# The last four experts of a mixture of experts as a program of their own, with rows and results summed in PSUM

## The chip, the cores and the metric

The kernel runs on one core of a Trainium2 chip. The time is the device time of one execution in microseconds. The kernel before was timed three times: 1445.76, 1450.27 and 1452.58 us, median 1450.27.

## The reference

Two blocks follow each other on 512 tokens of width 1024, all in float32. The first is attention with forget gates and a SwiGLU feed-forward part, the second a gated linear attention and a mixture of 64 experts. The change touches only the mixture and the norm behind it:

```python
hid = jax.nn.silu(xb @ w1[e]) * (xb @ w3[e])      # 1024 -> 256, for each token of expert e
ys = hid @ w2[e]                                  # 256 -> 1024
ys = ys * slot_gate[:, None]
out = jnp.zeros((n_tok + 1, dm)).at[slot_tok].add(ys)[:n_tok]
x = x + out
return rmsnorm(x, final_norm)
```

Each token goes to two experts. An expert has some 16 tokens of 512; w1, w3 and w2 of one expert are 1 MB each, so the mixture reads 192 MB of weights.

## The kernel before

The engines' programs are written by hand, in the order in which they run, with a semaphore for each hand-over. There is no scheduler.

Each expert gets 32 places (`C`), and four experts form a bunch (`BUNCH`), whose 128 places fill the partitions. There are 16 bunches and 64 experts (`EXPERTS`). If an expert had more than 32 tokens, a loop for extra blocks (`n_over`, behind a branch) would follow; with these inputs it is jumped over. For every bunch TensorE gathers the tokens (`tokens`) by four 512-column float32 products with a matrix of ones and zeros, turns them (`xT`), and turns the matrix of places (`placesT`, kept in `S4`).

Expert `b` takes these steps: `expert_in` multiplies its tokens by gate and up weights (32 products of 128 columns, in four column groups of the array), ScalarE's `silu`, VectorE's product `hid`, TensorE's `hidden_of` turns it, VectorE's `hT_out` copies it, `expert_out` multiplies it by the down weights (8 products of 256 columns), and ScalarE and VectorE copy two quarters of the result each (`y_of`). Gate/up results alternate between PSUM banks 2 and 3, down results between 6 and 7, and TensorE runs `expert_in(b)` ahead of `expert_out(b - 1)`, so that the small steps of one expert lie beside the products of another.

When a bunch's 128 rows are complete, ScalarE (`bunch_high`) and VectorE (`bunch_low`) scale them by the gates and split them into two fp32r halves. In the next bunch TensorE spreads them over the tokens, eight pieces of 128 tokens by 512 columns, two fp32r products each (`bunch_by_token`), and VectorE adds each piece to the residual in SBUF (`bunch_added`). For the last bunch this is other: ScalarE scales the matrix of places instead (`gated_places`), and when the last expert is done eight float32 products of 512 columns (L1961) alternate with eight additions (L2539). A tile of 128 tokens goes through ScalarE's squares (L806), VectorE's `mean_square` (L2621), a root on GpSimd (L2668), VectorE's `finish` (L2616) and an output transfer (L775, L779). Idle turns (L1816) are products whose result nobody reads; 18 stand in the last bunch.

Weights come by one queue, in this order: gate/up of expert e + 1, down of expert e. Six slots hold gate/up weights (`E_SLOTS`), five hold down weights (`D_SLOTS`). A slot is filled again when TensorE has used it:

```python
for e in range(D_SLOTS, EXPERTS):
    if e + 1 < EXPERTS:
        gate_up_in(e + 1, (e + 1) % E_SLOTS, e + 2 - E_SLOTS)
    down_in(e, e % D_SLOTS, e + 1 - D_SLOTS)
```

## Time and profile before

| | |
|---|---|
| timed runs, median (lowest, highest) | 1450.27 us (1445.76, 1452.58) |
| span of the profiled execution | 1449.5 us |
| its own time beside the span | not listed apart; the median lies 0.8 us over the span |
| TensorE busy | 1386.8 us, 96% |
| VectorE busy | 526.3 us, 36% |
| ScalarE busy | 522.3 us, 36% |
| mean granted TensorE clock | 0.993 of full |
| bytes moved | 293.22 MB, 202 GB/s over the span |

The span is counted from the first to the last instruction. The page's second part cuts it into 40 slices of 36.2 us. In it the data rate is 419 to 420 GB/s over the last third, except in the last slice. The page's chain is short in its sums, since only part of the span is listed by line; the timeline of the last 60 us shows the order there. In a timeline row TensorE's products in float32 are counted as two records each, products in fp32r as one, and ends of products are modelled, so the distance from one start to the next is the surer number.

### The profile page before, as it was taken

How to read it: one execution, taken by the hardware profiler on the slowest of the kernel's cores; microseconds unless marked ns; L12 is line 12 of the kernel's file. 1: busy time of each engine (PE TensorE's matmuls, PEld its weight loads, DVE VectorE, ACT ScalarE, POOL GpSimd, SP SyncE). 2: the span in 40 equal slices, each digit the busy share in tenths (PEclk: the TensorE clock that was granted, in tenths of full speed). 3: DMA queues.
4: the chain of work that ended last, by engine and by line, in shares of the span. 5: the costliest groups of instructions: out<-in, count | busy, mean ns of one | idle time of the engine just before them, and what ended most of it. 6: DMA issues, size and time to landing. Idle time of an engine off the chain costs nothing. (4 is left out here: it accounts for less than half of the span.)

```text
span 1449.5 us, 26659 instructions
## 1 busy us (share of the span) xinstructions
PE 1386.8 (96%) x11116; PEld 1038.9 (72%) x11116; DVE 526.3 (36%) x1256; ACT 522.3 (36%) x1096; POOL 474.6 (33%) x457
## 2 busy tenths in 40 slices
PE   6999999999999999999989999999999999889986
PEld 5788886668788888888868786866666665555553
DVE  3102107752221200221244604264554554454435
ACT  4325438863422322322345533342223222222222
POOL 5334545553544444444355854410000000000000
PEclk9999999999999999999999999999999999999999
DMA  5133215304133124231232311669999999999994
GB/s 188 59 118 116 96 59 173 112 16 160 58 117 105 41 94 153 73 116 61 89 116 73 106 69 59 241 253 382 410 419 419 419 419 420 419 420 420 420 420 183
DMA packets 89561, 293.22 MB, mean 202 GB/s; under 512 B 9308, under 2 KB 38144, under 8 KB 64864
## 3 DMA queue, kind: packets, MB, share of 16 engines
q1 hardware_dynamic: 89040, 290.35, 51.9%
q8 instruction: 90, 1.47, 0.4%
q0 software_dynamic: 288, 1.05, 0.2%
q14 instruction: 31, 0.25, 0.0%
q10 hardware_dynamic: 112, 0.09, 0.0%
HBM read 289.27 MB, written 2.13 MB: 201 GB/s over the span
## 5 line engine op out<-in xcount | busy, mean ns | idle before, releaser
L496 POOL TENSOR_TENSOR wring_halves<-wring,wring_halves 128x512 fp32r<-128x512 f32 x274 | 356.6, 1306 | 379.9 <-ACT wring_halves L491 378.2
L491 ACT CAST wring_halves<-wring 128x512 fp32r<-128x512 f32 x274 | 168.3, 621 | 433.2 <-PE ps L1223 412.2
L1221 PE MATMUL ps<-wring_halves,big_halves 128*128 128x512 f32 x612 | 241.6, 395 | 3.7 <-POOL wring_halves L496 2.6
L1221 PE MATMUL ps<-hT_halves,wring_halves 128*128 128x512 f32 x480 | 187.4, 390 | 2.4 <-DVE big_halves L1981 2.4
L1222 PE MATMUL ps<-big_halves,wring_halves 128*128 128x512 f32 x480 | 186.8, 389 | 0.0
L1223 PE MATMUL ps<-hT_halves,wring_halves 128*128 128x512 f32 x480 | 186.7, 389 | 0.0
L2668 POOL TENSOR_TENSOR rstd<-rstd,half 128x1 f32<-128x1 f32 (+1 forms) x21 | 13.6, 647 | 507.7 <-DVE rstd L2621 478.5
L1222 PE MATMUL ps<-wring_halves,hT_halves 128*128 128x512 f32 x436 | 170.7, 391 | 0.0
L1223 PE MATMUL ps<-wring_halves,hT_halves 128*128 128x512 f32 x436 | 170.6, 391 | 0.0
L1221 PEld LDWEIGHTS ps<-wring_halves,big_halves 128*128 128x128 f32 x612 | 115.4, 189 | 31.9 <-POOL wring_halves L496 5.7
L1742 PE MATMUL ps<-xn,fixed 128*128 128x512 f32 x256 | 119.2, 608 | 1.1 <-DVE fixed L2416 1.1
L1221 PEld LDWEIGHTS ps<-hT_halves,wring_halves 128*128 128x128 f32 x480 | 90.1, 188 | 22.5 <-POOL wring_halves L496 2.9
L1223 PEld LDWEIGHTS ps<-hT_halves,wring_halves 128*128 128x128 f32 x480 | 90.1, 188 | 18.9
L1222 PEld LDWEIGHTS ps<-big_halves,wring_halves 128*128 128x128 f32 x480 | 90.1, 188 | 18.8 <-issue 0.2
L2506 DVE COPY arena<-ps 32x256 f32<-32x256 f32 x128 | 54.3, 425 | 120.6 <-PE ps L1797 116.0
L1223 PEld LDWEIGHTS ps<-wring_halves,hT_halves 128*128 128x128 f32 x436 | 82.3, 189 | 17.6
L1222 PEld LDWEIGHTS ps<-wring_halves,hT_halves 128*128 128x128 f32 x436 | 82.5, 189 | 16.5
L2539 DVE TENSOR_TENSOR xres<-xres,ps 128x512 f32<-128x512 f32 x128 | 82.5, 683 | 22.1 <-PE ps L1823 18.0
L2160 DVE TENSOR_TENSOR arena<-arena,ps 128x512 f32<-128x512 f32 x22 | 15.0, 684 | 195.4 <-ACT arena L971 195.4
L1742 PEld LDWEIGHTS ps<-xn,fixed 128*128 128x128 f32 x256 | 46.3, 191 | 54.6 <-issue 52.3
L1769 PE MATMUL ps<-big,arena 128*32 128x128 f32 x2048 | 65.9, 279 | 8.8 <-DMA big<-in_moe_w_dram 8.2
L1110 ACT COPY arena<-ps 32x256 f32<-32x256 f32 x128 | 46.3, 361 | 64.2 <-PE ps L1797 63.5
(348 smaller groups left out, 1986.3 us busy)
## 6 DMA issues: line engine op xcount, KB each, us to landing
big<-in_moe_w_dram SPq DMA_DIRECT2D x90, 1024.0 KB, 24.7
wring<-in_moe_w_dram SPq DMA_DIRECT2D x70, 1024.0 KB, 25.2
wring<-in_ffn_w_in_dram SPq DMA_DIRECT2D x22, 1024.0 KB, 7.3
hT<-in_moe_w_dram SPq DMA_DIRECT2D x20, 1024.0 KB, 24.3
wring<-in_fox_w_in_dram SPq DMA_DIRECT2D x7, 2048.0 KB, 8.7
wring<-in_gla_w_in_dram SPq DMA_DIRECT2D x6, 2048.0 KB, 7.9
mkv<-in_moe_w_dram SPq DMA_DIRECT2D x12, 1024.0 KB, 26.1
wring<-in_ffn_w_out_dram SPq DMA_DIRECT2D x4, 2048.0 KB, 7.8
```

Of the source, the lines that this page charges most:

```text
L491: act.copy(hi, src).then_inc(s_hi, 1)
L496: pool.tensor_tensor(lo, src, hi, ALU.subtract).then_inc(s_lo, 1)
L1110: last = act.copy(rows[:, n * YG:(n + 1) * YG], bank(6 + j % 2)[n * C:(n + 1) * C, 0:YG])
L1221: pe.matmul(out, lhs[1], rhs[0], start=start, stop=False)
L1222: pe.matmul(out, lhs[0], rhs[1], start=False, stop=False)
L1223: return pe.matmul(out, lhs[0], rhs[0], start=False, stop=stop)
L1742: last = pe.matmul(bank(n), one_hots(g)[1][:, t, :], xn[:, t, n * 512:(n + 1) * 512], start=(t == 0), stop=(t == T - 1))
L1769: last = pe.matmul(o[i * C:(i + 1) * C, 0:2 * HG], xeT[:, k, r * C:(r + 1) * C], w[:, :, i // 2, :, i % 2], start=(k == 0), stop=(k == KD ...
L2160: dve.tensor_tensor(prod[f % 2], sg[f % 2], bank((2 * f + 1) % 8), ALU.mult).then_inc(s_hid, 1)
L2506: last = dve.tensor_copy(rows[:, n * YG:(n + 1) * YG], bank(6 + j % 2)[n * C:(n + 1) * C, 0:YG])
L2539: dve.tensor_tensor(d, d, bank(n), ALU.add).then_inc(done, 1)
L2668: rooted.inc(pool.tensor_tensor(v, v, half[0:v.shape[0], 0:v.shape[1]], ALU.pow))
```

## The change

Experts 60 to 63 leave the common loop, which now ends with expert 59 (`LB` = 60), and each engine gets a program for them that stands behind the branch for extra blocks.

- All results of such an expert go to one PSUM bank, number 7 (`work`): gate/up in columns 0 to 127, hidden in 128 to 191, down results in the last 256.
- The other seven banks hold the sum for the tokens: tiles 0 to 2 in two banks each, and the first half of tile 3. TensorE copies the residual rows there by products with the identity (`rows_so_far`, seven of 512 columns), adds the former bunch's results (`bunch_before`), and then each expert's results, by products whose inner dimension is that expert's 32 places (`places_added`): 14 of 256 columns an expert, in four rounds over four row groups of the array. The second half of tile 3 stays in SBUF, with the former bunch's part and, at the end, one product for all four experts, each added by VectorE.
- For the row groups, ScalarE spreads each expert's gated places over the four quarters of the partitions (`places_spread`, four copies of 32x512), and the down results are copied in place, two quarters by ScalarE and two by VectorE. VectorE also copies its two into `Y`, for the last product.
- Squares, scaling and gain of tiles 0 to 2 read PSUM. Tile 3 is squared in two halves.
- Down weights of expert 62 are asked for ahead of the gate/up weights of expert 63, which come in two halves with semaphores of their own.
- Idle turns: four behind each of experts 60 to 62, none elsewhere.
- Slots and counts of the loop for extra blocks are fitted to the new place; some semaphores are merged or renamed.

The core of the diff:

```diff
+        LB = EXPERTS - BUNCH
...
+        places_of = [hT_t[:, r * SEQ:(r + 1) * SEQ] for r in range(BUNCH)]
+        gated_places = hT_t[:, BUNCH * SEQ:(BUNCH + 1) * SEQ]
+        y_at = (BUNCH + 1) * SEQ
+        y_quarters = [hT_t[:, y_at + r * YG:y_at + (r + 1) * YG] for r in range(BUNCH)]
+        work = bank(7)
+        work_gu, work_h, work_y = work[:, 0:2 * HG], work[:, 2 * HG:3 * HG], work[:, 3 * HG:3 * HG + YG]
...
-            for e in range(D_SLOTS, EXPERTS):
-                if e + 1 < EXPERTS:
-                    gate_up_in(e + 1, (e + 1) % E_SLOTS, e + 2 - E_SLOTS)
+            for e in range(D_SLOTS, EXPERTS - 2):
+                gate_up_in(e + 1, (e + 1) % E_SLOTS, e + 2 - E_SLOTS)
                 down_in(e, e % D_SLOTS, e + 1 - D_SLOTS)
+            e = EXPERTS - 1
+            down_in(e - 1, (e - 1) % D_SLOTS, e - D_SLOTS)
+            sp.wait_ge(s_gu, e + 1 - E_SLOTS)
+            last_in = w13_slot(e % E_SLOTS)
+            for i in range(2):
+                ks = slice(i * KD // 2, (i + 1) * KD // 2)
+                for g, src in enumerate((W1, W3)):
+                    sp.dma_start(last_in[:, g, ks, :].rearrange("p k n -> p (k n)"), src[e][:, i * KD // 2 * FF:(i + 1) * KD // 2 * FF]).then_inc(s_l13 if i else s_e13[e % E_SLOTS], 16)
+            down_in(e, e % D_SLOTS, e + 1 - D_SLOTS)
...
+            def places_spread(r):
+                for n in range(4):
+                    last = act.copy(places_of[r][n * C:(n + 1) * C, :], gated_places[r * C:(r + 1) * C, :])
+                last.then_inc(s_S4g, 1)
...
+                    act.activation(gated_places, S4[(BUNCHES - 1) % 3].bitcast(F32), ACT.Copy, scale=gatecol[:, BUNCHES - 1:BUNCHES]).then_inc(s_S4g, 1)
...
+            for t in range(T - 1):
+                act.wait_ge(s_lrt, 4 * BUNCH - 1 + t // 2)
+                squares(6, t, bank(2 * t, 2))
+            wait(act, s_ss, squared[0] - 1)
+            act.activation(scr[0][:, 0:512], bank(6), ACT.Square, accum_out=ss[:, T - 1:T]).then_inc(s_ss, 1)
+            act.wait_ge(s_add, 8 * (BUNCHES - 2) + 2)
+            act.activation(scr[0][:, 512:D], xres[:, T - 1, 512:D], ACT.Square, accum_out=ss[:, T:T + 1]).then_inc(s_ss, 1)
...
+            def last_in(r):
+                e = LB + r
+                pe.wait_ge(s_e13[e % E_SLOTS], 32 * (e // E_SLOTS + 1))
+                w13 = w13_slot(e % E_SLOTS)
+                for k in range(KD):
+                    if e == EXPERTS - 1 and k == KD // 2:
+                        pe.wait_ge(s_l13, 32)
...
+            def rows_so_far(t, n):
+                pe.matmul(bank(2 * t + n), ident[:, :], xres[:, t, n * 512:(n + 1) * 512], start=True, stop=False, skip_group_check=True)
+            def bunch_before(t, n):
+                v = S4[(BUNCHES - 2) % 3][:, t * P:(t + 1) * P]
+                for half in (Ylo, Yhi):
+                    pe.matmul(bank(2 * t + n), v, half[:, n * 512:(n + 1) * 512], start=False, stop=False, skip_group_check=True)
+            ROUNDS = [[(0, 0), (0, 2), (1, 1), (1, 3)], [(2, 0), (2, 2), (3, 1)],
+                      [(0, 1), (0, 3), (1, 0), (1, 2)], [(2, 1), (2, 3), (3, 0)]]
+            def places_added(r, i):
+                n_before = 4 * r + i - 1
+                wait(pe, s_lrt, n_before)
+                for t, n in ROUNDS[i]:
+                    q = slice(n * C, (n + 1) * C)
+                    last = pe.matmul(bank(2 * t + n // 2)[:, n % 2 * YG:(n % 2 + 1) * YG], places_of[r][q, t * P:(t + 1) * P],
+                                     y_quarters[r][q, :], start=False, stop=(r == BUNCH - 1), skip_group_check=True)
+                last.then_inc(s_lrt, 1)
...
+            last_in(0)
+            pe.wait_ge(s_S4, BUNCHES - 1)
+            pe.wait_ge(s_yl, BUNCHES - 1)
+            v = S4[(BUNCHES - 2) % 3][:, (T - 1) * P:T * P]
+            pe.matmul(bank(6), v, Ylo[:, 512:D], start=True, stop=False)
+            pe.matmul(bank(6), v, Yhi[:, 512:D], start=False, stop=True).then_inc(s_cm, 1)
+            rows_so_far(0, 0)
+            rows_so_far(0, 1)
+            last_hidden(0)
+            for t in range(1, T - 1):
+                for n in range(2):
+                    rows_so_far(t, n)
+            last_down(0)
+            for t in range(T - 1):
+                for n in range(2):
+                    bunch_before(t, n)
+            pe.wait_ge(s_add, 8 * (BUNCHES - 2) + 1)
+            rows_so_far(T - 1, 0)
+            bunch_before(T - 1, 0)
+            for r in range(BUNCH - 1):
+                quarters_ready(r)
+                for i in range(4):
+                    places_added(r, i)
+                pe.wait_ge(s_lyD, 2 * r + 2)
+                idle_turns(4)
+                last_in(r + 1)
+                last_hidden(r + 1)
+                last_down(r + 1)
+            quarters_ready(BUNCH - 1)
+            for i in range(4):
+                places_added(BUNCH - 1, i)
             pe.wait_ge(s_S4g, 1)
-            pe.wait_ge(s_myA, EXPERTS)
-            pe.wait_ge(s_myD, EXPERTS)
-            for i in range(8):
-                t, n = divmod(i, 2)
-                wait(pe, s_add, 8 * (BUNCHES - 1) + i - 1)
-                pe.matmul(bank(n), gated_places[:, t * P:(t + 1) * P], Y[:, n * 512:(n + 1) * 512], start=True, stop=True).then_inc(s_cm, 1)
+            pe.wait_ge(s_lyD, 2 * BUNCH)
+            pe.matmul(work, gated_places[:, (T - 1) * P:T * P], Y[:, 512:D], start=True, stop=True).then_inc(s_cm, 1)
...
+                dve.tensor_copy(y_quarters[r][2 * C:4 * C, :], work_y[2 * C:4 * C, :]).then_inc(s_lyD, 1)
+                for n in range(2, 4):
+                    last = dve.tensor_copy(Y[r * C:(r + 1) * C, n * YG:(n + 1) * YG], work_y[n * C:(n + 1) * C, :])
+                last.then_inc(s_lyD, 1)
...
-            for t in range(T):
-                bunch_added(BUNCHES - 1, 2 * t)
-                if t:
-                    mean_square(t - 1)
-                bunch_added(BUNCHES - 1, 2 * t + 1)
-                if t:
-                    finish(t - 1)
...
+                    parts = [(slice(0, D), bank(2 * t, 2))]
+                else:
+                    parts = [(slice(0, 512), bank(6)), (slice(512, D), xres[:, t, 512:D])]
...
+            mean_square(0)
+            dve.wait_ge(s_cm, 8 * (BUNCHES - 2) + 2)
+            d = xres[:, T - 1, 512:D]
+            dve.tensor_tensor(d, d, work, ALU.add).then_inc(s_add, 1)
+            mean_square(1)
+            finish(0)
+            mean_square(2)
+            finish(1)
             mean_square(T - 1)
+            finish(2)
             finish(T - 1)
```

On TensorE, what stands around expert 63 before (L1769 gate/up, L1783 turning, L1797 down, L1816 idle turns):

```order
L1816 MATMUL ps<-fixed_halves 128x512 x6
L1769 MATMUL ps<-wring,arena 32x128 [waits moe_xT_out,moe_hidden,expert_gate_up_in_3]
L1769 MATMUL ps<-wring,arena 32x128 x15
L1769 MATMUL ps<-wring,arena 32x128 [waits moe_xT_out]
L1769 MATMUL ps<-wring,arena 32x128 x15
L1783 MATMUL ps<-ident,arena 64x64 [waits moe_hiddenT_out,moe_hidden]
L1783 MATMUL ps<-ident,arena 64x64
L1797 MATMUL ps<-wring,arena 32x256 [waits moe_y_out_act,moe_y_out_dve,expert_down_in_2,moe_hiddenT_out]
L1797 MATMUL ps<-wring,arena 32x256 x7
L1797 MATMUL ps<-wring,arena 32x256 [waits moe_y_out_act,moe_y_out_dve,expert_down_in_3,moe_hiddenT_out]
L1797 MATMUL ps<-wring,arena 32x256 x7
```

And now, for expert 62 (L1984 gate/up, L1993 turning, L2004 down, L2026 the 32-row products):

```order
L1984 MATMUL ps<-wring,arena 32x128 [waits expert_gate_up_in_2]
L1984 MATMUL ps<-wring,arena 32x128 x31
L1993 MATMUL ps<-ident,arena 64x64 [waits last_bunch_hidden]
L1993 MATMUL ps<-ident,arena 64x64
L2004 MATMUL ps<-wring,arena 32x256 [waits expert_down_in_2,last_bunch_hiddenT_out]
L2004 MATMUL ps<-wring,arena 32x256 x7
L2026 MATMUL ps<-hT 128x256 [waits last_places_gated,last_bunch_row_tiles_done,last_bunch_y_out_dve,last_bunch_y_out_act]
L2026 MATMUL ps<-hT 128x256 x3
L2026 MATMUL ps<-hT 128x256 [waits last_bunch_row_tiles_done]
L2026 MATMUL ps<-hT 128x256 x2
L2026 MATMUL ps<-hT 128x256 [waits last_bunch_row_tiles_done]
L2026 MATMUL ps<-hT 128x256 x3
```

Between an expert's steps nothing of another expert stands any more, and the 32-row products follow its down product.

At the start of the new program, behind expert 59's down product and the branch, TensorE has this for expert 60 (L2046, L2047 and L2015 the former bunch, L2009 residual rows):

```order
L1984 MATMUL ps<-big,arena 32x128 [waits expert_gate_up_in_0,moe_y_out_dve,moe_y_out_act]
L1984 MATMUL ps<-big,arena 32x128 x31
L2046 MATMUL ps<-arena_halves,fixed_halves 128x512 [waits moe_y_low_half,placesT_out]
L2047 MATMUL ps<-arena_halves,fixed_halves 128x512
L2009 MATMUL ps<-xres,ident 128x512 x2
L1993 MATMUL ps<-ident,arena 64x64 [waits last_bunch_hidden]
L1993 MATMUL ps<-ident,arena 64x64
L2009 MATMUL ps<-xres,ident 128x512 x4
L2004 MATMUL ps<-big,arena 32x256 [waits expert_down_in_0,last_bunch_hiddenT_out]
L2004 MATMUL ps<-big,arena 32x256 x7
L2015 MATMUL ps<-arena_halves,fixed_halves 128x512 x12
L2009 MATMUL ps<-xres,ident 128x512 [waits moe_y_added]
```

Before, expert 60's gate/up stood ahead of expert 59's down product, and the former bunch's products were spread over experts 61 and 62; the products with the identity are new.

On VectorE the end before was, for each tile, two additions (L2539), a row scaling (L2621) and a gain (L2616):

```order
L2539 TENSOR_TENSOR xres<-xres,ps 128x512 [waits moe_y_by_token,moe_y_added]
L2621 TENSOR_SCALAR rstd<-ss 128x1 [waits squares_summed]
L2539 TENSOR_TENSOR xres<-xres,ps 128x512 [waits moe_y_by_token,moe_y_added]
L2616 SCALAR_TENSOR_TENSOR xres<-xres,rstd,gainrow 128x1024 [waits root_taken]
L2621 TENSOR_SCALAR rstd<-ss 128x1 [waits squares_summed]
```

And now, from the first tile on:

```order
L2741 TENSOR_SCALAR rstd<-ss 128x1 [waits squares_summed,later_gainrow_in]
L2757 TENSOR_TENSOR xres<-xres,ps 128x512 [waits moe_y_by_token]
L2741 TENSOR_SCALAR rstd<-ss 128x1 [waits squares_summed]
L2751 SCALAR_TENSOR_TENSOR xres<-ps,rstd,gainrow 128x1024 [waits root_taken]
L2741 TENSOR_SCALAR rstd<-ss 128x1 [waits squares_summed]
L2751 SCALAR_TENSOR_TENSOR xres<-ps,rstd,gainrow 128x1024 [waits root_taken]
L2737 TENSOR_SCALAR both_eps<-ss 128x1 [waits squares_summed]
L2739 TENSOR_SCALAR rstd<-ss,both_eps 128x1 [waits squares_summed,dve_self]
L2751 SCALAR_TENSOR_TENSOR xres<-ps,rstd,gainrow 128x1024 [waits root_taken]
```

One addition is left, and the gain reads PSUM.

## Rows read from the trace of the kernel before

**Rows 1.** The page's parts 1 and 2: busy shares, and the DMA rate in slices.

```profile
PE 1386.8 (96%) x11116; PEld 1038.9 (72%) x11116; DVE 526.3 (36%) x1256; ACT 522.3 (36%) x1096; POOL 474.6 (33%) x457
...
GB/s 188 59 118 116 96 59 173 112 16 160 58 117 105 41 94 153 73 116 61 89 116 73 106 69 59 241 253 382 410 419 419 419 419 420 419 420 420 420 420 183
```

**Rows 2.** Chain of waits, last 150 us: start us, us, what.

```profile
1397.99 26.93 DMA wring<-in_moe_w_dram
...
1432.18 4.52 PE ps L1961 x6
```

**Rows 3.** Timeline, experts 60, 61 and 63: start, us, engine, line, form, count, idle before.

```profile
1403.09 2.03 PE L1769 MATMUL ps<-big,arena 128*32 128x128 f32 x64
...
1410.09 2.03 PE L1769 MATMUL ps<-big,arena 128*32 128x128 f32 x64 [0.52 <-DMA big<-in_moe_w_dram]
...
1424.97 2.06 PE L1769 MATMUL ps<-wring,arena 128*32 128x128 f32 x64 [0.30 <-DMA wring<-in_moe_w_dram]
```

**Rows 4.** Timeline, expert 63 from SiLU to the copies of its result.

```profile
1427.09 0.22 ACT L1104 ACTIVATE arena<-ps 128x64 f32<-128x64 f32 x1 [3.49 <-PE ps L1769]
...
1427.62 0.34 PE L1783 MATMUL ps<-ident,arena 128*64 128x64 f32 x4 [0.60 <-DVE arena L2500]
...
1428.01 0.23 DVE L2520 COPY arena<-ps 128x64 f32<-128x64 f32 x1 [0.44 <-PE ps L1783]
...
1429.93 1.07 PE L1797 MATMUL ps<-wring,arena 128*32 128x256 f32 x16 [0.98 <-issue]
...
1431.06 0.87 DVE L2506 COPY arena<-ps 32x256 f32<-32x256 f32 x2 [1.17 <-PE ps L1797]
```

**Rows 5.** Timeline, the end: squares, row scale, root, last products with gain.

```profile
1438.38 1.06 ACT L806 ACTIVATE arena<-xres 128x1024 f32<-128x1024 f32 x1 [0.95 <-DVE xres L2539]
...
1439.34 0.19 ACT L806 ACTIVATION_READ_ACCUMULATOR arena<-xres 128x1 f32 x1
...
1440.10 0.15 DVE L2621 TENSOR_SCALAR rstd<-ss 128x1 f32<-128x1 f32 x1
...
1440.33 0.55 POOL L2668 TENSOR_TENSOR rstd<-rstd,half 128x1 f32<-128x1 f32 x1 [2.06 <-DVE rstd L2621]
...
1440.91 1.28 DVE L2616 SCALAR_TENSOR_TENSOR xres<-xres,rstd,gainrow 128x1024 f32<-128x1024 f32 x1
...
1445.53 1.42 DVE L2616 SCALAR_TENSOR_TENSOR xres<-xres,rstd,gainrow 128x512 f32<-128x512 f32 x2 [0.66 <-POOL rstd L2668]
```

**Rows 6.** Timeline, the bunch before the last: split of its results on ScalarE and VectorE.

```profile
1408.81 1.15 ACT L1127 ACTIVATE arena_halves<-arena 128x1024 fp32r<-128x1024 f32 x1 [0.31 <-DVE arena L2506]
...
1410.09 1.29 DVE L2525 SCALAR_TENSOR_TENSOR arena_halves<-arena,arena_halves 128x1024 fp32r<-128x1024 f32 x1 [0.25 <-ACT arena_halves L1127]
```

**Rows 7.** Timeline of TensorE: four 512-column float32 products, and what follows.

```profile
1343.49 3.70 PE L1742 MATMUL ps<-xn,fixed 128*128 128x512 f32 x8
...
1347.12 1.07 PE L1797 MATMUL ps<-big,arena 128*32 128x256 f32 x16
```

**Rows 8.** Timeline: six idle turns, and what follows them.

```profile
1407.63 1.67 PE L1816 MATMUL ps<-fixed_halves 128*128 128x512 f32 x6
...
1409.23 0.34 PE L1783 MATMUL ps<-ident,arena 128*64 128x64 f32 x4
```

**Rows 9.** Groups of instructions, shapes apart: a ScalarE copy of 512 columns.

```profile
L1092 ACT COPY arena<-ps 128x512 f32<-128x512 f32 x32 | 18.7, 587 | 6.3 <-PE ps L1751 5.9
```

**Rows 10.** Timeline of TensorE in attention: a 32-row product, 64-row products, what follows.

```profile
254.51 0.69 PE L1411 MATMUL ps<-mkv 32*128 32x256 f32 x2
...
258.08 1.13 PE L1385 MATMUL ps<-arena 64*128 64x272 f32 x8
...
259.15 0.75 PE L1396 MATMUL ps<-ident,wring 128*128 128x128 f32 x4
```

**Rows 11.** Stretches: busy of each engine, granted clock, DMA share, GB/s.

```profile
1430.00:1432.00 2.00, 1.00 (x16) 0.40 (x16) 0.85 (x2) 0.72 (x2) 0.00 (x0) 1.00 0.00 0
...
1434.00:1436.00 2.00, 2.00 (x3) 0.62 (x2) 1.01 (x2) 0.00 (x0) 0.00 (x0) 0.50 0.00 0
```

205 lines of the change are left out of this document (116 added, 89 removed).

## The prediction

> **What bounds the kernel now.** I read the page's busy shares and slices first, then the chain of waits, then the timeline of the last 60 us, where every edit that moves work lies. TensorE is busy 96% of the span, but in the expert stage the data rate stands at 419 to 420 GB/s slice after slice [rows 1], and the chain there is made of weight transfers of 27 us each with a few TensorE pieces between [rows 2]: the weights bound that stage. The reader is to see it in the timeline too: the gate/up products of expert 61 and of expert 63 begin with a wait for a DMA, those of expert 60 do not, and from expert 61 (1410.09) to 63 (1424.97) one expert takes 7.44 us, the time of its 3 MB at 420 GB/s [rows 3]. So TensorE has about 7.4 us an expert, and what it does inside them is free. From 1424.97 on it is no longer so. The last expert's chain is serial: SiLU, VectorE's product, transposition, copy, down product, copy of the results, ready at 1431.93 [rows 4]. Then come eight 512-column products with 8 additions, squares, roots and gains to 1446.95 [rows 5], and the last output transfer to 1449.5. The part after the weights is 24.5 us.
>
> The sum is made against the profiled span, 1449.5 us. The page gives no other time for that execution; the median of the three timed runs, 1450.27, is 0.8 above it, and I add 0.8 at the end.
>
> **The change, part by part.** *Start of the new program.* Before, expert 60's gate/up ran at 1403.09, ahead of expert 59's down product, and 18 idle turns filled waits. Now expert 59 is finished first. Its down weights are the 1 MB queued ahead of nothing but expert 61's 2 MB, which landed at 1410.1; 2.1 MB at 420 GB/s is 5.0 us, so they land at 1405.1. Down product to the end of VectorE's copies is 1.13 + 0.87 = 2.0 [rows 4]: 1407.1. The branch over the loop for extra blocks now stands here. Before, it lay between 1431.0 and 1432.18, beside copies that ended at 1431.93; it costs between 0 and 1.1, I take 0.2. Expert 60's gate/up starts at 1407.3, 4.2 late. Behind it TensorE waits for the split of the former bunch: ScalarE's 1.15 and VectorE's 1.29 [rows 6] after 1407.1 give 1409.7.
>
> *TensorE's extra work, from 1409.7.* `rows_so_far` copies the residual rows into PSUM by 7 float32 products of 512 columns. Four of that form take 3.63 from start to next start [rows 7], 0.91 each: 6.35. The former bunch's 16 fp32r products (two for each of eight pieces) have the form of the idle turns, six in 1.60 [rows 8], 0.267 each: 4.27. Transposition 0.34 and down product 1.0: together 12.0, to 1421.7. The waits of the first expert's small steps lie beside these products. ScalarE's four copies a time of 32x512 (0.59 each by the row for 512 columns [rows 9], 2.4) and its gated places lie beside them too, and end long before 1421.7.
>
> *The 32-row products.* Each expert now has 14 float32 products of 256 columns in four rounds. No row shows four row groups at once. Below, a round can't be shorter than one of its products, 0.91 x 256/512 = 0.45; above, four in a line, 1.8 (a 32-row product by itself shows 0.69 [rows 10]). The nearest row is attention's 64-row products: eight records are four products of 272 columns, which take 1.07, two at a time, where four in a line would take 1.9 [rows 10]. So row groups do run side by side, and a pair costs 0.53. I take 0.53 a round, 2.1 an expert, and keep 4 x 0.45 = 1.8 (1.2 less on the whole) and 14 x 0.45 = 6.4 (17 more) for the range. The Trainium skill ("TensorEngine Tiling (Array Packing)", "Key Properties") says that changing the tiling mode drains TensorE; each expert now changes it two times more, and by that rule the sum would be a few tenths an expert longer. No row prices a change by itself, and the sum doesn't use it.
>
> The first expert's rounds end at 1423.8, its four idle turns (1.07) at 1424.9. **Only there does expert 61's gate/up begin, for which weights have lain since 1410.** The idle time that TensorE had while it waited for weights is smaller than what is added: 6.35 + 2.1 of new products, and 4.2 of late start.
>
> *Three more experts, now paced by TensorE.* All of them use one bank, so nothing of the next expert can start before the former's rounds and idle turns. From gate/up start to the end of the hidden copy is 1428.24 - 1424.97 = 3.27, one step to the down product 0.05, down product 1.13, a copy of 64x256 0.43 (as 32x256, half of the 0.87 for two), 0.05: 4.93 [rows 3, 4]. With rounds 2.1 and idle turns 1.07 the cycle is 8.1. That is longer than the 7.44 of the weights, so nothing is caught up. Expert 62 begins at 1433.0, expert 63 at 1441.1, and its quarters are copied at 1446.0. Before, its results were ready at 1431.93. **The new program loses 14.1 us here.** The weights are all in by 1430, so loading the last gate/up in halves is worth 0; were the weights last, it would be worth the half of 32 products, at most 1.0. Moving expert 62's down weights ahead of them is hidden the same way.
>
> *The end.* Before, from 1431.93 to 1449.5 it was 17.6. Now: three rounds and drain 1.8 to 1447.8; ScalarE's squares of three tiles, 1.06 + 0.19 each [rows 5], 3.75; two of half a tile, 0.6 + 0.19 each, 1.6: 1453.2. The last full product (0.91) and the one addition left lie beside the squares. Two row scalings 0.15 each: 1453.5. The root (0.55) hides behind the third tile's gain, 1.28: 1454.8. Last two gains 1.42: 1456.2. The output from there 2.55, as before: 1458.7. The end is 12.7 instead of 17.6: **4.9 come back**, since seven of eight additions no longer alternate with products, and three tiles are scaled straight from PSUM. A read of PSUM by VectorE in the gain is costed as the one from SBUF; bounds 0 and 0.2 a tile.
>
> *Clock.* At 1430 to 1432 TensorE was busy half the time, and from 1432 the granted clock fell, to 0.50 (1.2 GHz of 2.4) in 1434 to 1436 [rows 11]: three full products took 4.52 [rows 2] where 2.7 is their price. The new cycle has waits of 0.6, 0.4 and 0.5 round short products, then four idle turns. I give one such fall half a chance: 1.7 x 0.5 = 0.8. In the end before, such a fall was paid already.
>
> Merged and renamed semaphores, and VectorE's unconditional copy of 8 columns (some 0.1, beside a wait of TensorE): nothing.
>
> Sum: +14.1 - 4.9 + 0.8 = +10.0. Span 1459.5, median 1460.3.
>
> **Rivals.** (B) *Row groups in a line.* Rounds cost 6.4 instead of 2.1: 4 x 4.3 = +17 on the sum, 1477. For it: no row shows 32-row groups together. Against: the 64-row rows. The Trainium skill ("TensorEngine Tiling (Array Packing)", "Theoretical Speedup") gives up to 4 times for a dimension of at most 32; the 64-row rows show 1.8 of 2.
>
> (C) *The clock falls in every cycle.* Four falls at 1.7 instead of the 0.8 taken: +6, 1466. For it: the fall after 1430 to 1432. Against: rounds and idle turns follow each down product, where nothing did in 1431 to 1432.
>
> (D) *The other side: the backlog doesn't form, since TensorE's added products are cheaper than the rows of their kin.* The place is 1409.7 to 1424.9. With identity products at half of 0.91 (-3.2) and rounds at half of 0.53 (-1.05 four times, of which the last in part), expert 61 begins at 1420.7 and the cycle is 7.0, under the pace of the weights: expert 63 begins at 1434.8, and the median is 1452.5. From costs at about a third of the rows' on, the end's 4.9 outweigh the rest and it is not slower at all. For it: the identity product and 32 rows are special forms. Against: float32 products of every form in the trace follow their columns.
>
> (E) *The restructured end gives less*, because VectorE's gains queue behind each other: bounded by +1.5, inside the forecast's range.
>
> **Numbers.** Forecast 0.53 (own range 1455 to 1465), B 0.09, C 0.16, D 0.22 (0.12 within 0.5%, 0.10 faster). A difference under 0.5%, 7.3 us, can't be told from none. The forecast lies over that line by 2.7, so some of its own spread falls under it: slower 0.53 x 0.8 + 0.09 + 0.16 = 0.67; same 0.11 + 0.12 = 0.23; faster 0.10, the rest of D. The range is 1452 (D) to 1469 (above C), B left out.
>
> **What would show it.** Expert 61's gate/up waits for no DMA and starts 12 to 15 us after its weights; the chain of waits has no weight transfer after about 1405; the cycle of experts 61 to 63 is 8.1 with rounds of 0.53; the identity products take 0.91 each; the span ends 12.7 after expert 63's quarters are copied. Wrong it would be if experts 61 to 63 wait for weights in the new program, if rounds show under 0.3 or over 1, or if the granted clock falls more than once there.

## The result: 1460.4 us, 0.7% slower, and the profile after

The changed kernel takes 1460.38 us in the median of 4 runs (1459.04 to 1462.22), the kernel before 1449.62 in 4 runs beside them (1445.76 to 1452.58): ratio 1.0068, 95% interval 1.0045 to 1.0091. Timed again with more runs: 1461.27 (6 runs) against 1451.92 (21 runs), ratio 1.0065, 1.0052 to 1.0078. The profiled execution took 1462.22 us, with a span of 1460.2, so about 2 us lie around a span. It was the slowest of the four. Forecast were 1460.3 and a span of 1459.5. The 0.8 between the two is not the time around a span: an execution of the kernel before with the span of 1449.5 took 1451.29 us, 1.8 more. What the forecast says is a difference of 10.0 us; the two ratios give 9.9 and 9.4.

The page, against [rows 1]: TensorE does 3.8 us more, and the last two slices of the data rate are 380 and 67 instead of 420 and 183. The weights are in earlier, seen from the end, and a stretch without transfers stands behind them.

```profile
PE 1390.6 (95%) x11222; PEld 1042.8 (71%) x11222; DVE 519.5 (36%) x1248; ACT 530.8 (36%) x1110; POOL 475.2 (33%) x457
...
GB/s 186 71 104 115 96 92 157 92 71 103 90 83 116 70 104 116 104 69 87 62 115 107 82 116 21 276 282 401 421 419 419 419 420 419 419 420 420 420 380 67
```

The chain of waits, which answers to [rows 2] (start us, us, what). Its last weight transfer ends at 1391.3. From there it is TensorE with two stretches of "issue", in which the profile shows nothing that TensorE waits for.

```profile
1360.62 30.66 DMA hT<-in_moe_w_dram
...
1398.59 2.72 issue
...
1404.18 3.28 issue
...
1407.45 3.64 PE ps L1984 x64
...
1414.85 3.63 PE ps L2009 x8
```

TensorE in the new program, timeline. L1838 is expert 59's down product, L1984 gate/up, L1993 hidden, L2004 down, L2009 the identity products, L2015 the former bunch's, L2026 the 32-row products, L2038 the idle turns. It answers to [rows 3, 7, 8].

```profile
1401.31 1.93 PE L1838 MATMUL ps<-mkv,arena 128*32 128x256 f32 x16 [3.52 <-issue]
...
1407.45 3.64 PE L1984 MATMUL ps<-big,arena 128*32 128x128 f32 x64 [4.21 <-issue]
...
1414.78 3.70 PE L2009 MATMUL ps<-xres,ident 128*128 128x512 f32 x8
1418.41 1.07 PE L2004 MATMUL ps<-big,arena 128*32 128x256 f32 x16
1419.41 3.06 PE L2015 MATMUL ps<-arena_halves,fixed_halves 128*128 128x512 f32 x12
...
1423.72 2.00 PE L2026 MATMUL ps<-hT 32*128 32x256 f32 x28
1425.65 1.19 PE L2038 MATMUL ps<-fixed_halves 128*128 128x512 f32 x4
1426.77 2.04 PE L1984 MATMUL ps<-big,arena 128*32 128x128 f32 x64
1429.41 0.34 PE L1993 MATMUL ps<-ident,arena 128*64 128x64 f32 x4 [0.60 <-DVE arena L2717]
1430.08 1.07 PE L2004 MATMUL ps<-big,arena 128*32 128x256 f32 x16 [0.33 <-DVE arena L2723]
1431.74 2.00 PE L2026 MATMUL ps<-hT 32*128 32x256 f32 x28 [0.59 <-ACT hT L1232]
```

The reader is to see that neither expert 61's gate/up (1426.77) nor what follows waits for a DMA, where [rows 3] shows such waits; that a cycle from one gate/up to the next is 8.02 us (the next start is 1434.80); and that expert 60's gate/up takes 3.64 where 2.03 is usual. The stretches, with columns as in [rows 11] (busy of the engines, granted clock, DMA share, GB/s), tell why: TensorE had half the clock there, and not again until its last products were done (the granted clock is 1.00 from 1420 to 1454). In 1426 to 1428, with expert 61 just beginning, the DMA queues are empty.

```profile
1400.00:1410.00 10.00, 4.48 (x65) 3.25 (x69) 2.22 (x4) 1.87 (x3) 0.00 (x0) 0.50 1.01 416
1410.00:1414.00 4.00, 4.00 (x29) 2.33 (x18) 0.91 (x2) 2.78 (x6) 0.00 (x0) 0.58 1.01 411
...
1426.00:1428.00 2.00, 2.00 (x48) 1.59 (x50) 0.00 (x0) 0.00 (x0) 0.00 (x0) 1.00 0.01 4
```

The end, against [rows 5]: a square and a gain from PSUM, and the last output.

```profile
1447.24 0.43 DVE L2725 COPY hT<-ps 64x256 f32<-64x256 f32 x1 [1.19 <-PE ps L2004]
...
1449.43 1.02 ACT L829 ACTIVATE arena<-ps 128x1024 f32<-128x1024 f32 x1 [1.82 <-PE ps L2026]
...
1451.78 1.27 DVE L2751 SCALAR_TENSOR_TENSOR xres<-ps,rstd,gainrow 128x1024 f32<-128x1024 f32 x1
...
1456.54 0.94 SPq L803 DMA_DIRECT2D out_dram<-xres  x2
```

Expert 63's quarters are copied at 1447.67 (1447.24 + 0.43), and 12.5 us later the span ends; before it was 17.6 from the same step.

### The profile page after: what moved, and what is told of

It is laid out like the page before. It is cut to its first block and busy times, and to the rows that moved or that the text cites. A ratio compares the mean times of both kernels' runs of the same rounds, so it can differ in the third digit from the quotient of the medians.

```text
span 1460.2 us, 26845 instructions
## 1 busy us (share of the span) xinstructions
PE 1390.6 (95%) x11222; PEld 1042.8 (71%) x11222; DVE 519.5 (36%) x1248; ACT 530.8 (36%) x1110; POOL 475.2 (33%) x457
## 5 line engine op out<-in xcount | busy, mean ns | idle before, releaser
L1262 PE MATMUL ps<-wring_halves,big_halves 128*128 128x512 f32 x612 | 241.3, 394 | 3.8 <-POOL wring_halves L504 2.7
L1783 PE MATMUL ps<-xn,fixed 128*128 128x512 f32 x256 | 118.6, 605 | 1.1 <-DVE fixed L2530 1.1
L2620 DVE COPY arena<-ps 32x256 f32<-32x256 f32 x120 | 50.9, 424 | 119.5 <-PE ps L1838 114.9
L1783 PEld LDWEIGHTS ps<-xn,fixed 128*128 128x128 f32 x256 | 45.9, 189 | 54.1 <-issue 51.9
L2653 DVE TENSOR_TENSOR xres<-xres,ps 128x512 f32<-128x512 f32 x112 | 71.9, 684 | 17.9 <-PE ps L1859 17.4
L1810 PE MATMUL ps<-big,arena 128*32 128x128 f32 x1920 | 62.4, 281 | 9.2 <-DMA big<-in_moe_w_dram 8.6
L1264 PE MATMUL ps<-wring_halves,big_halves 128*128 128x512 f32 x176 | 68.5, 389 | 0.0
```

The costliest lines, as they stand in the source:

```text
L1262: pe.matmul(out, lhs[1], rhs[0], start=start, stop=False)
L1264: return pe.matmul(out, lhs[0], rhs[0], start=False, stop=stop)
L1783: last = pe.matmul(bank(n), one_hots(g)[1][:, t, :], xn[:, t, n * 512:(n + 1) * 512], start=(t == 0), stop=(t == T - 1))
L1810: last = pe.matmul(o[i * C:(i + 1) * C, 0:2 * HG], xeT[:, k, r * C:(r + 1) * C], w[:, :, i // 2, :, i % 2], start=(k == 0), stop=(k == KD ...
L2620: last = dve.tensor_copy(rows[:, n * YG:(n + 1) * YG], bank(6 + j % 2)[n * C:(n + 1) * C, 0:YG])
L2653: dve.tensor_tensor(d, d, bank(n), ALU.add).then_inc(done, 1)
```

## The experiments

The theory: the loss is TensorE's added work (identity products 6.35, rounds 2.1 an expert, idle turns 1.07 an expert) in a stretch where nothing covers it, plus the late start of expert 60. Rivals: the branch, which showed 3.3 us where 0.2 was forecast; the clock's fall; the order of the last weights. All ratios are to the kernel before on the same chip. Executions of one kernel differ: 29 of the kernel before lie between 1445.91 and 1455.08 us. Part of that comes ahead of the part studied: the gate/up of expert 59 begins anywhere from 1390.7 to 1395.3 in the traces. So I compare traces by distances between steps, and totals by ratios; a trace shows one execution, and a ratio shows all.

### The changed kernel again

> The changed kernel itself, once more, for a second trace and more executions beside those of the experiments. Expected: ratio 1.006 to 1.008, 1460 to 1462 us; half clock for 10 us or more behind expert 59's down weights again; expert 60's gate/up 3.6 us; expert 60 to 61 19 us if TensorE stops ahead of expert 60, as in the first trace, before its first product. If that stop of 3.3 us belongs to one execution and not to the kernel, it is 0.1 to 0.3 us here, expert 60 to 61 stays 19.3 us, and expert 59 starts later by about as much.

```profile
1403.23 1.42 PE L1838 MATMUL ps<-mkv,arena 128*32 128x256 f32 x16 [2.03 <-issue]
...
1405.65 3.64 PE L1984 MATMUL ps<-big,arena 128*32 128x128 f32 x64 [1.01 <-ACT arena L1133]
...
1424.51 2.04 PE L1984 MATMUL ps<-big,arena 128*32 128x128 f32 x64
```

Ratio 1.0065. Timeline of TensorE: VectorE's copies of expert 59's result end at 1405.54, and expert 60's gate/up follows 0.11 later, through the same branch. So the stop of 3.3 us belongs to an execution, not to the branch's own price. Expert 59 begins at 1393.25 instead of 1391.33, which takes back most of it. From expert 60 to 61 it is 18.86 us (19.32 in the first trace), with half clock for gate/up again. That half clock lasted 6.8 us, from 1403.8 to 1410.6, and not the 10 or more that I expected; in the first trace it was 13.7, from 1399.7 to 1413.4. This execution was the fastest of its six, as the first was the slowest of its four.

### Without the loop and its branch

The program for further blocks and its test are left out (with these tokens it takes no turn).

```diff
-            with pe.If(n_over > 0):
-                with pe.Fori(0, n_over) as i:
-                    ...
```

> The changed kernel with the loop for extra blocks and its branch left out on all engines (these inputs need no extra block). In the trace of after, TensorE stands idle for 3.3 us from the end of expert 59's copies (1404.2) to expert 60's gate/up (1407.45), and then runs at half clock to about 1413.4. Theory 1: the gap is the branch, behind which TensorE has no code at hand while the transfer engines are full of weights. Then here the gap is below 0.3 us, expert 60's gate/up takes 2.0 instead of 3.6 because no long idle time stands ahead of it (or stays slow, if the 2.7 us wait for expert 59's down weights alone lets the clock fall), and the kernel gains 3 to 6 us on after. Theory 2: the gap is a wait for expert 60's weights or for a copy by another engine; then it stays and nothing changes.

```profile
1403.91 1.94 PE L1821 MATMUL ps<-mkv,arena 128*32 128x256 f32 x16 [3.56 <-issue]
...
1407.03 3.64 PE L1938 MATMUL ps<-big,arena 128*32 128x128 f32 x64 [1.18 <-DVE arena L2574]
...
1426.30 2.04 PE L1938 MATMUL ps<-big,arena 128*32 128x128 f32 x64
```

1461.48 us, ratio 1.0066 (1.0047 to 1.0085): nothing gained, where the first theory had 3 to 6 us. Half clock and the 19.3 us to expert 61 stay. TensorE waits 3.56 us ahead of expert 59's down product here, with no branch near. That is the wait for its weights: they land 28.3 us after their issue at 1375.5, at 1403.8, and the product starts at 1403.91. In the kernel before, expert 60's gate/up and six idle turns stood ahead of this product, and TensorE had no such wait.

### Without the identity products

The residual rows are missing from the seven banks' sums; the former bunch's first product starts each bank.

```diff
-                    pe.matmul(bank(2 * t + n), v, half[:, n * 512:(n + 1) * 512], start=False,
+                    pe.matmul(bank(2 * t + n), v, half[:, n * 512:(n + 1) * 512], start=(half is Ylo),
...
-                    rows_so_far(t, n)
```

> The changed kernel without the seven identity products that copy the residual rows into PSUM; the sum of tiles 0 to 2 and half of tile 3 then lacks the residual. Theory 1 (TensorE's own work is the bound from expert 60 on): the end comes earlier by all seven products, 7 x 0.91 = 6.3 us, or a little more if they ran at half clock, and the gate/up of expert 61 still waits for no DMA. Rival (weights or small steps bound): under 2 us.

```profile
1409.53 3.64 PE L1984 MATMUL ps<-big,arena 128*32 128x128 f32 x64 [4.42 <-issue]
...
1422.69 2.04 PE L1984 MATMUL ps<-big,arena 128*32 128x128 f32 x64
```

1457.29 us, ratio 1.0032 (1.0018 to 1.0046). From expert 60 to 61 it is 13.16 us instead of 19.32: 6.16 less, for 6.35 forecast. In the total it is 0.0033 of 1452, 4.8 us (with both intervals 2 to 7.6), which holds the forecast's 6.3 and leaves out the rival's "under 2" only just. This execution shows a stop of 3.5 us ahead of expert 60 too.

### Without the idle turns

```diff
-                idle_turns(4)
```

> The changed kernel without the twelve idle turns behind experts 60 to 62. If the clock doesn't need them: the cycle of experts 61 to 63 falls from 8.02 to 6.9 and the end comes 3.4 us earlier. Rival (they keep the clock up): the granted clock falls to half once or more between 1424 and 1450, each fall costs about 1.7, and the gain is 1.7 or less, or a loss.

```profile
1424.10 2.05 PE L1984 MATMUL ps<-big,arena 128*32 128x128 f32 x64
...
1431.00 2.03 PE L1984 MATMUL ps<-wring,arena 128*32 128x128 f32 x64
```

1457.15 us, ratio 1.0036 (1.0023 to 1.0048). The cycle falls from 8.02 to 6.90, by the turns' own time, and the granted clock is 0.99 in the mean of 1411 to 1449: in this ending the turns don't keep the clock up. They cost three times 1.1 us of the loss, and by the clock's record they bought nothing. The ratio fell by 0.0029, 4.2 us, for 3.4 expected.

### The weights in the order of the kernel before

```diff
-            for e in range(D_SLOTS, EXPERTS - 2):
+            for e in range(D_SLOTS, EXPERTS):
...
-                    if e == EXPERTS - 1 and k == KD // 2:
-                        pe.wait_ge(s_l13, 32)
```

> The changed kernel with the weight transfers as before: expert 63's gate/up whole and ahead of expert 62's down weights. By the sum all weights lie ready 10 us before they are used, so the time stays that of after within 0.3%, cycle 8.02. Rival (order or size of the last transfers matters, also through the queue of transfer issues on SyncE): a change of 2 us or more, and a wait for a DMA at expert 62 or 63.

```profile
1405.93 2.07 PE L1974 MATMUL ps<-big,arena 128*32 128x128 f32 x64 [1.03 <-ACT arena L1125]
...
1423.32 2.04 PE L1974 MATMUL ps<-big,arena 128*32 128x128 f32 x64
```

1460.50 us, ratio 1.0063 (1.0041 to 1.0086), the same as the changed kernel; no gate/up of experts 61 to 63 waits for weights. Halves and order are worth nothing while TensorE is late. This execution kept the full clock through expert 60. Its half clock came earlier, with expert 59's gate/up, which took 3.64 us and left a wait of only 0.94 ahead of expert 59's down product. Expert 60 to 61 is 17.39 us there: close to the forecast's 17.6, which was made at full clock, and 1.5 less than the 18.86 with half.

### Idle products ahead of expert 59's down product

Twelve products of 512 columns fill TensorE's wait for expert 59's down weights.

```diff
+            pe.wait_ge(s_S4, BUNCHES)
+            pe.wait_ge(s_myA, LB - 2)
+            pe.wait_ge(s_myD, LB - 2)
+            for _ in range(12):
+                pe.matmul(bank(7), S4[(BUNCHES - 1) % 3][:, 0:P], S4[(BUNCHES - 1) % 3], start=True, stop=True)
```

> The changed kernel with twelve idle products of 512 columns ahead of expert 59's down product, where TensorE waits 3.5 us for that expert's down weights. If the fall of the clock to half that follows this wait is what made expert 59's down product and expert 60's gate/up 0.9 and 1.6 us longer (my theory of the clock's price), the granted clock stays full through 1400 to 1413 us, expert 60's gate/up takes 2.1 us instead of 3.64, and the time is 2 to 3 us below the changed kernel, ratio 1.005. Rival: the backlog of transfers at expert 60 and 61 takes the gain back, or the idle products themselves delay the down product; then the time is that of the changed kernel within 0.7 us.

```profile
1403.60 2.02 PE L1989 MATMUL ps<-big,arena 128*32 128x128 f32 x60 [1.39 <-DVE arena L2625]
1409.36 0.42 PE L1989 MATMUL ps<-big,arena 128*32 128x128 f32 x4 [3.74 <-issue]
...
1409.00:1415.00 6.00, 5.64 (x17) 2.48 (x18) 1.13 (x3) 3.30 (x6) 0.00 (x0) 0.72 1.02 416
...
q8 instruction: 1, 0.02, 1.2%
...
1426.03 2.05 PE L1989 MATMUL ps<-big,arena 128*32 128x128 f32 x64
```

1462.57 us, ratio 1.0074 (1.0056 to 1.0092): my theory missed in the total. Timeline, one stretch, and a row of the DMA view from 1404 to 1410: the clock did stay full through expert 60's gate/up, as expected. But TensorE then stopped for 3.74 us with 60 of the gate/up's 64 records done (30 of its 32 products), all weights and operands there, and behind that stop the clock fell after all. The fall was moved, not saved. In the stop lies a 16 KB transfer of instructions, which starts at 1406.84 and ends at 1407.99, 1.4 us before TensorE goes on. In the first trace of the changed kernel and in the run without identity products one ends 1.6 us before the end of their stops too.

### The same without the loop

The program for further blocks is left out in addition.

> The changed kernel with the twelve idle products ahead of expert 59's down product, and without the loop and its test. With the loop, TensorE stopped for 3.74 us in the middle of expert 60's 64 gate/up products, 60 of them done and no engine or transfer awaited, a 16 KB instruction transfer landed 1.3 us before it went on, and the clock fell to half right behind. Theory: the stop is TensorE waiting for its own instructions, which it has to load anew behind the test; without the test it goes, the clock stays full to the end, and expert 60 to 61 falls from 22.4 us to about 17.5; the time is 3 to 5 us below the run with the loop, 1457.5 to 1459.5, ratio 1.004 to 1.005. Rival: the stop is a late instruction transfer that the queues of weights hold up, test or none; then a stop of over 3 us stands at another instruction and the time is the same within 1.5 us.

```profile
1407.53 2.07 PE L1943 MATMUL ps<-big,arena 128*32 128x128 f32 x64 [1.18 <-DVE arena L2579]
...
1424.78 2.04 PE L1943 MATMUL ps<-big,arena 128*32 128x128 f32 x64
```

1458.86 us, ratio 1.0043 (1.0031 to 1.0056), 4.5 us below the run with the loop, as expected. No stop, full clock to the end, and 17.25 us from expert 60 to 61 instead of 22.43. So this stop fits the loop ahead of this code, though it does not come each time: with the loop at this place four traces of eight have it, and the second trace above has none. Without the idle products the loop's removal gained nothing. The two cures together were worth 0.0022 of the changed kernel's ratio, 3.2 us (0.6 to 5.8), and neither alone showed a gain.

### VectorE adds the residual rows

```diff
+                        dve.tensor_tensor(bank(i), bank(i), xres[:, i // 2, i % 2 * 512:(i % 2 + 1) * 512], ALU.add).then_inc(s_oh, 1)
...
-                    rows_so_far(t, n)
...
-            ROUNDS = [[(0, 0), (0, 2), (1, 1), (1, 3)], [(2, 0), (2, 2), (3, 1)],
+            ROUNDS = [[(0, 0), (0, 2), (1, 1), (1, 3)], [(2, 0), (2, 2)],
...
             for r in range(BUNCH - 1):
+                last_in(r + 1)
                 quarters_ready(r)
                 for i in range(4):
                     places_added(r, i)
-                pe.wait_ge(s_lyD, 2 * r + 2)
-                idle_turns(4)
-                last_in(r + 1)
```

Gate/up and hidden use bank 6 and down results bank 7; the whole of tile 3 stays in SBUF, so ScalarE copies its quarters for the last products too, and an expert has twelve 32-row products instead of fourteen. Four things change at once here: the rows' additions, the idle turns, tile 3 and the order.

> The changed kernel with three of its additions to TensorE taken off: the seven identity products that carry the residual rows into PSUM are replaced by six additions of VectorE in PSUM, the idle turns are out, and the 32-row products are twelve an expert in four rounds instead of fourteen; the next expert's gate/up products stand ahead of the rounds; the last row tile stays in SBUF and takes two full products at the end. If the loss of the changed kernel is TensorE's extra work (theory), expert 60 to expert 61 falls from 19.3 to about 13, an expert's cycle from 8.0 to about 6.5, and the time is 8 to 11 us below the changed kernel, 1449 to 1453 us: level with the kernel before, ratio 0.999 to 1.002. Rival: the six additions of some 0.6 us each stand in VectorE's row ahead of the second expert's gate and hold it, and expert 61's weights are next late; then the gain stays under 6 us, ratio above 1.003.

```profile
1412.79 2.48 DVE L2734 TENSOR_TENSOR ps<-ps,xres 128x512 f32<-128x512 f32 x4
...
1415.78 2.04 PE L1985 MATMUL ps<-big,arena 128*32 128x128 f32 x64
1417.75 1.94 PE L2028 MATMUL ps<-hT 32*128 32x256 f32 x24
...
1421.34 2.08 PE L1985 MATMUL ps<-wring,arena 128*32 128x128 f32 x64
```

1451.26 us, ratio 1.0003 (0.9988 to 1.0019): the whole loss is gone, 9 us below the changed kernel. Expert 60 to 61 is 9.47 us, and the later cycle 6.2, with the next gate/up beside the copies that the rounds wait for. VectorE's additions (0.62 each) lie beside TensorE's other work. The forecast for 60 to 61 was 13; I had not taken off what the reordering saves: the rounds, 1.9 us, no longer stand between the two. By the two runs above, the identity products are worth 4.8 of the 9 us and the idle turns 4.2, each give or take 2 to 3; what the order and tile 3 add in the total can't be told from the noise, though the cycle without idle turns fell from 6.90 to 6.20. The clock was at half for expert 60's gate/up here as well, and once more for expert 63's rounds.

### The same with the idle products, and then without the loop

> The kernel with VectorE's row additions, four rounds and no idle turns between experts, and the twelve idle products ahead of expert 59's down product. If the two gains add, it is 1 to 3 us below the run without the idle products, 1447 to 1451 us, ratio 0.998 to 1.000, the first of these kernels not slower than before. Rival: with the shorter cycle the weights of expert 62 and 63 are what ends the wait, and the clock's gain is lost there: within 0.7 us of the run without the idle products.

```profile
1407.31 0.42 PE L1990 MATMUL ps<-big,arena 128*32 128x128 f32 x4 [1.85 <-issue]
```

1451.24 us, ratio 1.0002 (0.9988 to 1.0016): no gain over the run without them, so the rival's number came out. Its reason did not show: in the trace no gate/up of experts 61 to 63 waits for a DMA, but TensorE stops for 1.85 us inside expert 60's (a 16 KB instruction transfer ends 1.3 us before it goes on). This trace is of the fastest of the twelve executions. The next kernel has the program for further blocks left out in addition.

> The version with VectorE's row additions and the twelve idle products, without the loop and its test. In the run with the loop TensorE stopped for 1.85 us inside expert 60's gate/up. If the test is what makes it, expert 60 to 61 falls from 9.8 to about 7.9 us and the time is 1 to 2 us below the run with the loop, ratio 0.9985 to 0.9995, the first one below the kernel before by more than the interval if the 2 us are real. Rival: expert 61's gate/up weights land when the stop ends, and TensorE waits there as long; then nothing is gained, within 0.7 us.

```profile
1404.74 2.06 PE L1944 MATMUL ps<-big,arena 128*32 128x128 f32 x64 [1.18 <-DVE arena L2582]
...
1412.93 2.06 PE L1944 MATMUL ps<-big,arena 128*32 128x128 f32 x64
```

1447.58 us, ratio 0.9969 (0.9958 to 0.9980). It is the fastest of all, 4.3 us below the kernel before, but it can't serve tokens that need further blocks. Expert 60 to 61 is 8.19 us, with no stop. The gain over the run with the loop is 4.8 us by the ratios (2.2 to 7.4), more than the 1 to 2 that its stop explains, and more than I expected. From expert 59's gate/up to the end the two traces differ by 2.1 us (54.2 and 52.1), which the stop covers; what the rest is stays open.

### The kernel before: without its loop, and with eight banks at the end

> The kernel before without the loop for further blocks of experts and its test (it takes no turn with these tokens); nothing else is changed. In the kernel before, no wait of over 2 us stands at that place, so I expect no change, within 2 us, ratio 0.999 to 1.001. Rival: each engine's test of the count costs something at the end whatever the kernel; then the time is 1 to 3 us below.

```profile
1433.70 5.93 PE L1917 MATMUL ps<-arena,fixed 128*128 128x512 f32 x12 [1.18 <-DVE arena L2462]
```

1449.70 us, ratio 0.9988 (0.9978 to 0.9997): 1.7 us less, which both expectations allow. Against this kernel the fastest version's advantage is 0.9969/0.9988, 0.2%, or 2.8 us (0.7 to 4.9). The wait ahead of the last products is 1.18 us with the branch and without it, so in those two traces the branch cost nothing there.

The trace shows something else. In the kernel before the same twelve records take 7.34 us, since the granted clock was 0.50 in part of them [rows 11]; here it stayed at 1.00 and they take 5.93. The row of the kernel before:

```profile
1432.18 7.34 PE L1961 MATMUL ps<-arena,fixed 128*128 128x512 f32 x12 [1.18 <-DVE arena L2506]
```

Expert 63's copies end at 1433.45, 16.2 us before the end, instead of 17.6. So about 1.3 us of the kernel before's ending was the price of half clock in that execution.

For the banks, VectorE reads each product from a bank of its own too:

```diff
-                wait(pe, s_add, 8 * (BUNCHES - 1) + i - 1)
-                pe.matmul(bank(n), gated_places[:, t * P:(t + 1) * P], Y[:, n * 512:(n + 1) * 512], start=True, stop=True).then_inc(s_cm, 1)
+                pe.matmul(bank(i), gated_places[:, t * P:(t + 1) * P], Y[:, n * 512:(n + 1) * 512], start=True, stop=True).then_inc(s_cm, 1)
```

> The kernel before, with one edit: the last eight products go each into a PSUM bank of its own, so that none of them waits for VectorE to have added an earlier one. This is the part of the new ending that needs no new program. In the kernel before, each of those products waits for an addition; if that wait is what spreads them over the end, the end is 1.5 to 3 us shorter than before, ratio 0.998 to 0.999. Rival: the additions, one after another on VectorE, set the end by themselves; then the time is that of the kernel before within 0.5 us, and the only gain of the new ending is that the additions are gone.

```profile
1431.62 8.76 PE L1960 MATMUL ps<-arena,fixed 128*128 128x512 f32 x16 [2.60 <-issue]
...
1439.94 0.68 DVE L2546 TENSOR_TENSOR xres<-xres,ps 128x512 f32<-128x512 f32 x1
1440.69 1.28 DVE L2622 SCALAR_TENSOR_TENSOR xres<-xres,rstd,gainrow 128x1024 f32<-128x1024 f32 x1
1441.89 0.68 DVE L2546 TENSOR_TENSOR xres<-xres,ps 128x512 f32<-128x512 f32 x1
...
1443.30 1.28 DVE L2622 SCALAR_TENSOR_TENSOR xres<-xres,rstd,gainrow 128x1024 f32<-128x1024 f32 x1
```

1451.36 us, ratio 1.0004 (0.9991 to 1.0016): the rival. VectorE alone sets the pace of this end: two additions of 0.68, a row scaling and a gain of 1.28 make 2.61 us a tile, as before, and the products' waits hide in it. This trace has a stop too: TensorE waits 2.60 us ahead of the last products instead of 1.18, behind the branch, and a 16 KB instruction transfer ends 1.5 us before it goes on. The end is 19.2 us from expert 63's copies, 17.8 without the stop's 1.4, so no gain hides behind it. What the new ending gives back comes from the additions that are gone and from the clock, not from the free banks.

## Why the prediction was right, and where a term was off

By its own steps; times are starts in us, with the first and the second trace of the changed kernel.

| step | forecast | first | second |
|---|---|---|---|
| expert 60's gate/up | 1407.3 | 1407.45 | 1405.65 |
| expert 60 to 61 | 17.6 | 19.32 | 18.86 |
| expert 61's gate/up | 1424.9 | 1426.77 | 1424.51 |
| cycle | 8.1 | 8.02 | 8.02 |
| expert 63's gate/up | 1441.1 | 1442.82 | 1440.55 |
| from copied quarters to the end | 12.7 | 12.5 | 12.6 |
| span | 1459.5 | 1460.2 | 1458.0 |

*Start of the new program.* Its time in the first trace is right by luck, as two of its parts are not. The branch was sized at 0.2 from a range of 0 to 1.1; it measured 3.3 in one trace and 0.1 in the other. Expert 59's down product began at 1401.3 and 1403.2, not at 1405.1, because the whole stream of weights was 3.8 and 1.9 us ahead of the profile before, by as much as executions differ. (The step itself was right: from expert 59's gate/up to its down product it is 9.98 us in both traces, 9.9 in the forecast.) The two cancelled.

*TensorE's extra work.* The eight identity records, four products of two each, take 3.63 from start to next start, 0.91 a product as sized from [rows 7]. The former bunch's twelve took 2.9 from start to next start, for 3.2. Leaving the identity products out took 6.16 off the distance, for 6.35. Rival D (cheaper products) fell by that: the product with the identity costs what its kin of 512 columns cost.

*The 32-row products.* Four rounds take 1.93, 0.48 each, for 2.1 and 0.53: four row groups run side by side, and rival B is out. Fourteen products at 0.45 would be 6.3, so it is 3.3 times as fast. The Trainium skill ("TensorEngine Tiling (Array Packing)", "Theoretical Speedup") gives up to 4; rounds with three products instead of four are part of what is missing, since 14 in four rounds can't be over 3.5. Its rule that a change of tiling mode drains TensorE ("Key Properties") has no visible price here: the full products behind the rounds start at 1425.65, ahead of the modelled end of the rounds' last record at 1425.72, so no gap shows.

*Three more experts.* The cycle 8.02 for 8.1, no wait for weights, and the queues empty at 1426: TensorE paces it, as forecast. *The end* 12.5 and 12.6 for 12.7; the gain from PSUM took 1.27 and the one from SBUF 1.28 [rows 5], so of the bounds of 0 and 0.2 a tile it was 0, and rival E's 1.5 did not show. Of the 5 us that came back, some 1.3 is the half clock that the kernel before had in its last products and this ending did not; the rest, 3.8, is the additions.

*Clock.* This is the second term that was mis-sized: 0.8, as half a chance of one fall of 1.7, in the cycles of experts 61 to 63. No fall came there (rival C is out), with or without idle turns. It came earlier, at a place that the forecast did not look at: finishing expert 59 first leaves TensorE waiting 2.0 to 3.5 us for that expert's down weights, and half clock follows. In the four runs in which idle products filled that wait, it did not come there. Half clock lengthens the down product from 1.07 to 1.93 and 1.42, and expert 60's gate/up with what follows by 1.5 to 2.0 (19.32 and 18.86 against 17.25 and 17.39 at full clock). Together that is 2.9 and 1.9 us instead of 0.8. Twelve of the 18 idle turns of the kernel before stood around this very product. The kernel before had a half clock just ahead of it, with expert 59's gate/up, which waited 3.04 us for its weights and took 3.57 us instead of 2.03:

```profile
1395.17 3.57 PE L1769 MATMUL ps<-hT,arena 128*32 128x128 f32 x64 [3.04 <-DMA hT<-in_moe_w_dram]
```

It cost nothing there, since expert 61's gate/up, two experts on, was again waiting for its weights [rows 3].

So the size of the loss stood on the counted products and held. That the median was hit within 0.1 us is luck, since its interval is some 2 to 3 us to each side. The spans show how the parts went against each other. In the first trace the branch added 3.1 to the forecast, the clock 2.1 and the rest -0.7, and the earlier stream of weights took off 3.8, which leaves the span 0.7 us over the forecast. In the second the branch gave -0.1, the clock 1.1, the rest -0.6 and the stream -1.9, which leaves it 1.5 under. The trade can be read off: expert 63's quarters are copied 15.7 and 13.5 us later than its results were ready before, for 14.1 forecast, against 5 saved at the end. With the residual rows added by VectorE, which had the time, no idle turns and the next gate/up ahead of the rounds, the ratio is 1.0003.

## What to carry to other kernels

Where the weights set the pace (7.4 us an expert here), work on TensorE is free as long as it fits. In the last few experts it stops being free once it exceeds the idle time left, and each product must then be counted at the price of its kin in the trace. An engine with room (VectorE, 36% busy) should do the additions, and the next gate/up should stand ahead of products that wait for a copy. When a step is moved, look at what the wait in its new place does to the clock of the products behind it. Idle products in that wait kept the clock full, and idle turns behind the rounds did nothing for it; but the time fell only where no other stop followed (ratio 1.0043 without the loop, 1.0074 with it).

## What the runs showed of the hardware

- In five executions TensorE stopped with nothing awaited that the profile shows: for 3.3, 3.5, 3.7 and 1.85 us in the new program, and for 1.4 us in the kernel before with eight banks. Two of the stops lie inside the products of one matrix. Each time a 16 KB instruction transfer of about 1.1 us ended 1.3 to 1.6 us before TensorE went on. In four of them weights flowed at over 400 GB/s; in the fifth (1.4 us) almost nothing did. In the four traces with the loop at this place and without a stop, such a transfer had ended by 1401.5, over 4 us before expert 60's gate/up; in the two with a stop just ahead of that gate/up, none had ended since 1391.4. That TensorE waits for its instructions fits all of this, and no such stop stood in the four traces without the loop. But five of ten traces with the loop have none either, and no run here changed the instruction transfers alone, so it stays an inference.
- Half clock followed many waits of TensorE of 1.87 to 3.7 us, in the kernel before as well as in the changed one, and lasted up to 13.7 us in a line. It did not follow every one. In the kernel before with eight banks, expert 62's gate/up waited 2.39 us and still took 2.02; in the kernel before without its loop, expert 60's waited 2.10 and took 2.03, while expert 62's waited 1.87 and took 3.39. In the kernel before it came at the end too, where waits of 0.98 and 1.18 us lay round short products. What decides it stays open. Waits of about 0.6, 0.3 and 0.6 us in every cycle of 8 or 6.9 us did not bring it.
- A round of three or four 32-row float32 products of 256 columns, each in a row group of its own, takes 0.48 us, hardly more than the 0.45 that one product's columns cost (half of the 0.91 for 512).
- ScalarE's square and VectorE's gain of 128x1024 cost the same from PSUM (1.02 and 1.27 us) as from SBUF (1.06 and 1.28), and VectorE's addition in PSUM 0.62 us for 512 columns.
